# Low parts moved to VectorE, evictions put first, and rows spread by DMA in an eight-core decoder layer

## The edit

Six edits. The first two weight quarters, then the second token tile, then the next two quarters are loaded, where it was four quarters and then the tile. The low parts of quarters 1 to 3 are VectorE's, where they were GpSimd's; the first products go over the quarters in pairs. In the down projection VectorE's eviction of a bank stands ahead of the low part that goes with it. In the first norm VectorE scales token tiles 4 and 5 as well (GpSimd did). The last norm's two rows and the bias of the gate are loaded by a broadcasting DMA to all 128 partitions, and GpSimd's spreading of them goes.

```diff
@@ -552,9 +552,11 @@
         def start_sync(sp):
-            for n in range(4):
-                load_first(sp, n)
+            load_first(sp, 0)
+            load_first(sp, 1)
             load_first_xt(sp, 1)
+            load_first(sp, 2)
+            load_first(sp, 3)
             load_xt(sp, 0, 0, [1])
@@ -774,9 +776,9 @@
             eng.wait_ge(sem("f_hi"), n + 1)
-            if n == 1:
-                eng.wait_ge(sem("f_split"), 1)
+            if n == 4:
+                eng.wait_ge(sem("f_split"), 4)
             ops.tensor_tensor(lo, quads(s)[2 * f + a], hi, ALU.subtract).then_inc(sem("f_split"), 1)
@@ -828,8 +830,8 @@
             first_hi(act, 1)
+            first_b_hi(act, 1)
             first_hi(act, 2)
-            first_b_hi(act, 1)
             first_hi(act, 3)
@@ -926,7 +928,10 @@
             first_b_lo(dve, 0)
+            first_lo(dve, 1, nc.vector)
             first_b_lo(dve, 1)
+            first_lo(dve, 2, nc.vector)
+            first_lo(dve, 3, nc.vector)
             b_lo(dve, A11, 1)
@@ -1010,7 +1015,7 @@
         def ffn_pool(pool, beside):
-            for n in range(1, len(FIRST)):
+            for n in range(4, len(FIRST)):
                 first_lo(pool, n, nc.gpsimd)
@@ -1121,9 +1126,8 @@
-            for k in range(2):
-                for n in range(4):
-                    first(n, 0, 0, range(k, k + 1))
+            for n, k in ((0, 0), (1, 0), (0, 1), (1, 1), (2, 0), (2, 1), (3, 0), (3, 1)):
+                first(n, 0, 0, range(k, k + 1))
             for n in range(4):
@@ -1215,9 +1219,9 @@
                     for q in range(4):
+                        down_evac(dve, g, j, q)
                         for n in ahead[q:q + 1]:
                             unit_lo(dve, n)
-                        down_evac(dve, g, j, q)
             for n in step_lo(7 * LAST + 6):
@@ -1250,8 +1254,8 @@
             ln_inverse(dve, 1)
-            ln_gain(dve, 6)
-            ln_gain(dve, 7)
+            for tt in range(4, TT):
+                ln_gain(dve, tt)
@@ -1304,17 +1308,11 @@
-        def ln_gain_pool(pool, tt):
-            pool.wait_ge(sem("ln_n"), ln_order(tt, ALL))
-            pool.wait_ge(sem("ln_gb_in"), 32)
-            nc.gpsimd.tensor_tensor(X[:, tt, :], X[:, tt, :], lng_t, ALU.mult).then_inc(sem("ln_g_p"), 1)
         def ln_offset(pool, h):
-            pool.wait_ge(sem("ln_g"), 10)
+            pool.wait_ge(sem("ln_g"), 12)
             for tt in range(4 * h, 4 * h + 4):
@@ -1323,8 +1321,7 @@
                 if h:
-                    pe.wait_ge(sem("ln_g"), 10)
-                    pe.wait_ge(sem("ln_g_p"), 2)
+                    pe.wait_ge(sem("ln_g"), 12)
                 else:
@@ -2162,7 +2159,7 @@
             nc.vector.tensor_scalar(ve[:, 0:1], mv[:, 0, 1:2], EPS, None, ALU.add).then_inc(sem(n), 1)
-            dve.wait_ge(sem(f"g_own_in{r}"), 34)
+            dve.wait_ge(sem(f"g_own_in{r}"), 34 if r < 3 else 32)
@@ -2209,7 +2206,10 @@
             for dst, src in zip(G_LN[r], (ln_g, ln_b)):
-                sp.dma_start(dst[0:1, :], src[r:r + 1, :]).then_inc(sem(f"g_own_in{r}"), 16)
+                if r < 3:
+                    sp.dma_start(dst[0:1, :], src[r:r + 1, :]).then_inc(sem(f"g_own_in{r}"), 16)
+                else:
+                    sp.dma_start(dst, src[r].partition_broadcast(P)).then_inc(sem(f"g_own_in{r}"), 16)
@@ -2431,7 +2431,7 @@
             sp.wait_ge(sem("ya"), H_A)
-            sp.dma_start(BPLE[0:1, :], b_ple.unsqueeze(0)).then_inc(sem("odd_or_bple_in"), 16)
+            sp.dma_start(BPLE, b_ple.partition_broadcast(P)).then_inc(sem("odd_or_bple_in"), 16)
             sp.wait_ge(sem("own_y"), 2)
@@ -2443,8 +2443,6 @@
             lo_mix(pool, B_IF)
-            for tt in (4, 5):
-                ln_gain_pool(pool, tt)
             select_pool(pool)
@@ -2464,9 +2462,6 @@
             spread_params(pool, 2)
-            pool.wait_ge(sem("odd_or_bple_in"), 16 * FI + 16)
-            nc.gpsimd.partition_broadcast(BPLE, BPLE[0:1, :]).then_inc(sem("odd_or_bple_in"), 1)
-            spread_params(pool, 3)
@@ -2728,7 +2723,7 @@
-            dve.wait_ge(sem("odd_or_bple_in"), 16 * FI + 17)
+            dve.wait_ge(sem("odd_or_bple_in"), 16 * FI + 16)
             dve.wait_ge(sem("own_used"), O_PLE + 1)
```

## What the kernel has to compute

```python
x = layer_norm(DEEPNORM_ALPHA * x + 0.5 * swiglu(x, ffn_wg[i, 0], ffn_wu[i, 0], ffn_wd[i, 0]),
               ln_g[i, 0], ln_b[i, 0])
mix = token_mix(x, ...)
x = layer_norm(DEEPNORM_ALPHA * x + mix, ln_g[i, 1], ln_b[i, 1])
x = layer_norm(DEEPNORM_ALPHA * x + 0.5 * swiglu(x, ffn_wg[i, 1], ffn_wu[i, 1], ffn_wd[i, 1]),
               ln_g[i, 2], ln_b[i, 2])
gate = jax.nn.sigmoid(x @ w_ple_gate[i] + b_ple_gate[i])
x = layer_norm(DEEPNORM_ALPHA * x + gate * (p[i] @ w_ple[i]), ln_g[i, 3], ln_b[i, 3])
```

## Baseline

| | before |
|---|---|
| median of 3 runs | 1227.03 us (1226.6 to 1227.21) |
| profiled execution | 1228.35 us, span of its slowest core 1226.6 us |
| spans of the 8 cores | 1217.2 to 1226.6 us |
| TensorE busy | 1191.4 us, 97% of the span |
| VectorE, ScalarE, GpSimd busy | 777.0, 501.0, 394.3 us |
| chain that ended last | TensorE 85%, VectorE 6%, DMA 4%, GpSimd 2% |
| read and written | 175.38 MB, 32.24 MB |

### Its profile

The page is one execution under the profiler, slowest core; times in us unless marked ns, Lnnn a source line. Parts: engine busy times, 40 slices in busy tenths (PEclk is TensorE's granted clock), DMA queues, the critical chain, the costliest instruction groups (busy, mean ns, idle before and its releaser), DMA issues.

```text
span 1226.6 us, 14356 instructions; the slowest of 8 cores (1217.2 to 1226.6 us)
## 1 busy us (share of the span) xinstructions
PE 1191.4 (97%) x5597; PEld 988.2 (81%) x5597; DVE 777.0 (63%) x859; ACT 501.0 (41%) x632; POOL 394.3 (32%) x244
## 2 busy tenths in 40 slices
PE   5999999999999999999999999999999999999996
PEld 4888888888888878888888888988877777877885
DVE  4585655565555657676576388941255446699888
ACT  4433334333343345254433326311143444558773
POOL 4256455464454435155402700102223113000001
PEclk9999999999999999999999999999999999999998
DMA  9446345453454499697732013105244554699991
GB/s 277 162 165 220 146 122 176 168 190 140 130 167 164 156 236 279 201 261 212 206 113 71 20 52 86 35 1 172 84 144 156 174 166 157 213 341 308 342 348 44
DMA packets 60033, 208.62 MB, mean 170 GB/s; under 512 B 7211, under 2 KB 7595, under 8 KB 49982
## 3 DMA queue, kind: packets, MB, share of 16 engines
q1 hardware_dynamic: 58782, 203.15, 51.7%
q10 hardware_dynamic: 1184, 4.55, 1.0%
HBM read 175.38 MB, written 32.24 MB: 169 GB/s over the span
## 4 chain that ended last, share of the span: by engine, by line
PE 85%; DVE 6%; DMA 4%; POOL 2%; ACT 1%; issue 1%; SPq 0%; DVEq 0%; ACTq 0%
PE banks L1103 10%; PE banks L1104 10%; PE banks L1102 10%; PE banks L410 7%; PE banks L411 7%; PE banks L412 7%; PE banks L404 6%; PE banks L752 5%; PE banks L755 5%; PE banks L754 5%; PE banks L406 3%; PE banks L1697 2%; DMA raw<-in_w_split 2%; POOL segments L229 1%; PE banks L1705 1%; DVE x_transposed L376 1%
## 5 line engine op out<-in xcount | busy, mean ns | idle before, releaser
L229 POOL TENSOR_TENSOR segments<-raw,segments 128x1024 fp32r<-128x1024 f32 x25 | 67.9, 2722 | 226.0 <-ACT segments L224 197.9
L801 POOL TENSOR_TENSOR segments<-sums,segments 128x512 fp32r<-128x512 f32 x60 | 83.5, 1404 | 148.1 <-ACT segments L794 148.1
L1102 PE MATMUL banks<-x_transposed,segments 128*128 128x512 f32 x320 | 124.5, 389 | 0.0
L1103 PE MATMUL banks<-x_transposed,segments 128*128 128x512 f32 x320 | 124.5, 389 | 0.0
L1104 PE MATMUL banks<-x_transposed,segments 128*128 128x512 f32 x320 | 124.5, 389 | 0.0
L410 PE MATMUL banks<-x_transposed,segments 128*128 128x512 f32 (+1 forms) x256 | 99.7, 389 | 17.4 <-POOL segments L780 7.3
L224 ACT CAST segments<-raw 128x1024 fp32r<-128x1024 f32 x56 | 58.3, 1048 | 131.7 <-DMA raw<-in_w_split 85.6
L969 ACT COPY mixer<-banks 128x512 f32<-128x512 f32 x60 | 35.3, 589 | 160.7 <-PE banks L1104 159.8
L411 PE MATMUL banks<-x_transposed,segments 128*128 128x512 f32 (+1 forms) x256 | 98.0, 383 | 0.0
L412 PE MATMUL banks<-x_transposed,segments 128*128 128x512 f32 (+1 forms) x256 | 97.8, 382 | 0.0
L1102 PE MATMUL banks<-mixer_parts,segments 128*128 128x512 f32 x240 | 93.4, 389 | 0.0
(11 more groups left out here) (275 smaller groups left out, 2863.8 us busy)
## 6 DMA issues: line engine op xcount, KB each, us to landing
mixer<-in_w_own SPq DMA_DIRECT2D x36, 1024.0 KB, 11.9
raw<-in_w_split SPq DMA_DIRECT2D x57, 512.0 KB, 4.4
mixer<-in_w_ffn SPq DMA_DIRECT2D x42, 512.0 KB, 6.4
own_weights<-in_w_own SPq DMA_DIRECT2D x12, 1024.0 KB, 12.9
h_sums<-mixer SPq DMA_DIRECT2D x11, 1024.0 KB, 4.1
d_sums<-mixer SPq DMA_DIRECT2D x11, 1024.0 KB, 5.2
raw<-in_w_ffn SPq DMA_DIRECT2D x20, 512.0 KB, 5.0
own_weights<-h_sums SPq DMA_DIRECT2D x39, 256.0 KB, 4.7
```

The costliest lines, as they stand in the source:

```text
L229: nc.gpsimd.tensor_tensor(lo, raw[n % 2], hi, ALU.subtract).then_inc(w_split, 1)
L801: nc.gpsimd.tensor_tensor(lo, src, hi, ALU.subtract).then_inc(sem("f_split"), 1)
L1102: nc.tensor.matmul(bank, wh[:, c], BH[j][:, k, :], start=first, stop=False, skip_group_check=True)
L1103: nc.tensor.matmul(bank, wh[:, c], BL[j][:, k, :], start=False, stop=False, skip_group_check=True)
```

## On the chip

New time over old: 0.991, so faster.

The changed kernel takes 1217.57 us (median of 5 runs) beside 1227.21 us of the kernel before: the ratio is 0.991, with a 95% interval of 0.9893 to 0.9927, so 9.0 to 13.1 us are saved. In the profiled execution it took 1214.95 us.

A forecast was written before the change was run, and what follows sets the result against it. TensorE was taken to bound the kernel, busy 1191.4 of 1226.6 us, so only stalls could be won back: 6.8 + 2.0 + 1.4 + 2.5 = 12.7 us off 1227.0 gives 1214.3 us, range 1209 to 1219.

The forecast's parts named there:

- the four places: Where stalls of TensorE were to be won back: first weight quarters, down projection, first norm, last projection; 12.7 us in all.
- the start: First weight quarters: TensorE idles 6.76 us for GpSimd's late low part; VectorE making it wins back 6.5 to 7 us.
- The down products: Down projection: two TensorE waits for an eviction, 2.7 us, behind a late low part; eviction first wins back 2 us.
- The norm: First norm: TensorE waits for the scaling of token tiles 6 and 7; VectorE without GpSimd wins back 1.4 us.
- The end: Before the last projection: VectorE operations run long beside GpSimd's spreading of rows; loading these by DMA wins back 2.5 us.
- The feared case: Three 512 KB broadcasts land after the last projection, holding up bias and last norm some 15 us: 1229 us; slower 0.02.

## Looking back

### Why the prediction was right, and where it was off

The forecast was 1214.3 us in a range of 1209 to 1219, faster with a chance of 0.95. Measured were 1217.57 us and a ratio of 0.991 (0.9893 to 0.9927). The direction and the four places were right, and so was the start as the largest of them; the time came 3.3 us above the point.

**The main cause is the start.** The kernel before gave the low parts of the second to fourth weight quarters to GpSimd, and GpSimd's first such operation began only at 11.4 to 12.8 us on the eight cores, 2.6 to 5.0 us after its input was ready. TensorE stood still meanwhile. On the slowest core of the kernel before (us in total, times, longest us):

```profile
PE banks L410 <- POOL segments L780: 7.3, 2, 6.8
```

Over the eight cores this wait was 3.3 to 7.3 us, 5.2 in the mean; after, TensorE's waits for low parts of any quarter, GpSimd's or VectorE's, are 0 to 1.0. With the start's edits alone, the first matmul of the seven-product scheme came at 54.7 us where it was 60.8 (54.3 with the whole change). With only the three low parts moved to VectorE it came at 55.5; with only the loads and matmuls reordered, at 58.7. With GpSimd's first low part pushed from 12.0 to 14.4 us instead, by a select put ahead of it, that matmul came 2.2 us later. The prediction counted 6.5 to 7 us; the traces of the profiled executions give 6.5. How much of it reaches the end is less sure: with the start's edits alone the mean span of the undisturbed cores was 4.8 us shorter over five executions (standard errors 0.5 to 0.6 of each mean), and with all the other edits and not these, 5.0 us.

Part of the start's gain is not waiting but pace. On core 7 the first matmuls start 0.43 us apart, which for 512 columns is TensorE's level of 1.2 GHz, and later ones 0.23 us apart, its level of 2.4 GHz. The profile's granted clock reads 1.00 in both stretches, so only the rows show it. Before, the pace changed near 20.7 us, after TensorE had idled until 14.9:

```profile
20.28 0.63 PE L411 MATMUL banks<-x_transposed,segments 128*128 128x512 f32 x1
20.71 0.50 PE L412 MATMUL banks<-x_transposed,segments 128*128 128x512 f32 x1
21.05 0.40 PE L410 MATMUL banks<-x_transposed,segments 128*128 128x512 f32 x1
```

The same core after:

```profile
9.95 0.63 PE L411 MATMUL banks<-x_transposed,segments 128*128 128x512 f32 x1
10.38 0.44 PE L412 MATMUL banks<-x_transposed,segments 128*128 128x512 f32 x1
10.66 0.39 PE L410 MATMUL banks<-x_transposed,segments 128*128 128x512 f32 x1
```

It changes near 10.4, and 9 matmuls go at the slow pace where 15 did: 6 times 0.2 us is 1.2 us of this core's 7.8. Its waits for low parts, 7.3 us before and 0.6 after, are the rest. The page "TensorE: Matmul & The Clock Gate" of the Trainium skill ("Part 1") gives 426.7 and 215.7 ns from start to start for 512 columns at the two levels; the trace agrees at the lower level, with 0.43 us, and shows a little more at the upper, 0.23 us.

**The down products.** Said: 2.0 us, because VectorE sat in a low part whose data was late while an eviction was due. The trace of before bears that reading out. On its slowest core VectorE waits 4.63 us for the low part's data, the eviction follows, and TensorE, idle for 1.37 us, goes on at 451.67:

```profile
449.79 1.23 DVE L714 TENSOR_TENSOR x_transposed<-own_weights,x_transposed 128x1024 fp32r<-128x1024 f32 x1 [4.63 <-ACT x_transposed L699]
450.93 0.68 DVE L765 SCALAR_TENSOR_TENSOR x_and_later<-banks,x_and_later 128x512 f32<-128x512 f32 x1
```

Measured: the stretch from the first down product to the first transpose of the norm is 206.4 us before and 204.8 after. That the new order is the reason is not shown. The stretch scatters by core in either order, from 204.0 up: 206.3 in the mean over 32 cores of the five kernels with the old order, 205.1 over 18 cores of the three with the new. That is 1.2 us between the orders, but the kernels of the old one lie between 204.7 and 207.6, those of the new between 204.0 and 205.7, and 204.7 is the kernel that has only the first low parts on VectorE. With the whole start and the old order it was 206.2. So the scatter from execution to execution is as large as what the edit is said to give. And the mechanism is not gone: on the slowest core after, an eviction at 449.48 us stands behind a low part that came late, at 447.27, and took 2.29 us beside one of GpSimd's where the one above took 1.23; TensorE waits 1.3 us for it. The order of the evictions wasn't tried by itself.

**The norm.** Said: 1.4 us. Measured: from the norm's first transpose to its last 38.5 us before and 36.9 after, 1.6 less, the same in every kernel that had the edit and in none that hadn't. Beside GpSimd VectorE took 2.3 us to scale a tile, alone 1.16.

**The end.** Said: 2.5 us, from three operations of VectorE that ran long beside GpSimd's spreading. The first of them, on the slowest core of before:

```profile
1200.03 1.65 DVE L2169 SCALAR_TENSOR_TENSOR x_and_later<-x_and_later,misc 128x512 f32<-128x512 f32 x1
```

Measured: the stretch of the own tokens, from the last projection matmul of the attention's keys and queries to the last low-by-high matmul of the last projection, went from 168.1 to 165.7 us, and with only the spreading put back it was 167.8. By the mean spans of the undisturbed cores this one edit is worth 1.4 us (each beside the kernel before on its own chip), by the stretch 2.1. The feared case, broadcasts that land too late, did not come: VectorE went on to the bias without idle time before it.

The page "SBUF — State Buffer" of the Trainium skill ("SBUF: two separate sides") says that VectorE and GpSimd have one pair of ports in common, held by one operation at a time: "the other fully blocks". The trace agrees: 0.68 to 0.75 us alone, 1.46 to 1.65 beside a spread of 1.66 us; no run here tells a shared port from another cause. The same page says that transfers use ports of their own, and the trace agrees: the rows by DMA, 1.56 MB more read, left VectorE's operations in that stretch at 0.68 to 0.75 us.

**The step that failed is the reading of the sum as the time.** The prediction took four stalls, 12.7 us in all, off the median. The profiled execution comes near: 12.4 us in the mean of the cores, of which 0.4 lie in a stretch that no edit touches. But that execution took 1214.95 us, and the other two to compare took 1217.13 and 1217.57. Over five executions the mean span of the undisturbed cores is 1211.4 us and not 1209.8, so 10.9 us is the gain that repeats (beside 1222.2 of before, from one execution; on two other chips before had 1222.3 and 1223.4 over seven or eight), and some 1.6 us of the 12.4 were the luck of one execution. Near as the four terms came, they were borne out in that execution alone: over several, the start's edits alone and all the others alone gave 4.8 and 5.0 us, 9.8 in all. Which stage the others lost it in is open, as they have no trace. What varies is seen in what has: the first matmul starts between 6.5 and 11.6 us in the traced cores, by when the first data land, and the down products take 204.0 to 208.3 us on the undisturbed cores of all kernels. The time is that of the slowest core, so such scatter goes into it, and what was predicted was one core's path.

### What to carry to other kernels

Look at the first 20 us of a timeline for an engine whose first operation starts long after its input is ready, and give the first dependent work to an engine that is up: here this was half of the gain, for three operations of 0.7 us. Where VectorE shows operations at twice their usual length, look for GpSimd at the same microseconds; when they lie on the path, the cheap cures are to give VectorE all of the work (four tiles in the time of two) or to let a DMA do GpSimd's. Judge a gain of 1% by the mean of the cores over several executions, for one profiled execution flattered it here by 1.6 us of 12.4.

### What the runs showed of the hardware that was not expected

GpSimd ran memsets within the first microsecond of the execution but nothing else before 10.4 us. With low parts as its first real work they began at 10.4 to 14.9 us in the 24 cores of three kernels, 1.7 to 5.8 us after their input was ready; with a small select first, that began at 13.5 to 14.3 us in eight cores and the low part right behind. Where its first such operation had no input before 16.8 us, it began 0.1 us after it, so the delay is not added behind the input. What GpSimd does in that time wasn't measured. The page "GPSIMD Engine Reference" of the Trainium skill ("Terminology") speaks of kernel libraries that are loaded into GpSimd's memory at run time; no run here shows that it is this.

Besides, the same low part of 128x512 took GpSimd 1.25 to 1.3 us when alone and 2.2 to 2.3 us beside VectorE, and VectorE 0.69 us. The section "Elementwise — side-by-side cycle accounting" of that page gives 4497 and 2293 ns for 2048 elements on the two engines; the trace agrees for VectorE, with 2.28 to 2.29 us for low parts of 128x2048, and no run here has that size on GpSimd.
